# Two rows of gate and up weights to a partition, in seven slots of twice the size

**Profile.** One profiled execution on the slowest core, in us unless ns is written; L12 is line 12 of the kernel. 1 busy time (PEld: TensorE's weight loads), 2 busy tenths in 40 slices (PEclk: granted clock), 3 DMA queues, 4 the chain that ended last, 5 costly groups with the idle time before them and its releaser, 6 DMA issues.

```text
span 2390.0 us, 24196 instructions
## 1 busy us (share of the span) xinstructions
PE 1856.1 (78%) x10354; PEld 1029.6 (43%) x10354; DVE 532.6 (22%) x1143; ACT 287.4 (12%) x709; POOL 58.6 (2%) x97
## 2 busy tenths in 40 slices
PE   6999998999998999978766675766666666765665
PEld 3767785767785677544222221212121222221221
DVE  1244322244323337753000010000010000000001
ACT  1113211113221012311000000000000000000001
POOL 1000000000000200110000000000000000000000
PEclk9999999999999999998878887788787878887887
DMA  9743542444464341376999999999999999999996
GB/s 304 242 158 141 192 163 99 146 165 143 167 224 142 105 141 36 106 293 260 423 421 423 423 421 422 423 423 422 422 423 423 422 422 423 423 422 422 423 423 281
DMA packets 150034, 714.45 MB, mean 299 GB/s; under 512 B 11801, under 2 KB 16345, under 8 KB 96559
## 3 DMA queue, kind: packets, MB, share of 16 engines
q1 hardware_dynamic: 144064, 697.08, 72.7%
q10 hardware_dynamic: 3591, 9.92, 1.2%
q0 software_dynamic: 2272, 5.90, 1.1%
HBM read 709.05 MB, written 3.80 MB: 298 GB/s over the span
## 4 chain that ended last, share of the span: by engine, by line
PE 50%; DMA 41%; DVE 5%; ACT 1%; issue 1%; SPq 1%; POOL 0%; DVEq 0%; ACTq 0%
DMA arena<-in_w_up_dram 34%; PE banks L805 14%; PE banks L2460 6%; DMA arena<-in_w_down_dram 4%; PE banks L1677 4%; PE banks L895 3%; PE banks L1686 3%; PE banks L903 2%; DMA arena<-in_w_mods_dram 2%; PE banks L2489 2%; PE banks L810 2%; PE banks L2425 2%; PE banks L923 1%; PE banks L1719 1%; PE banks L951 1%
## 5 line engine op out<-in xcount | busy, mean ns | idle before, releaser
L2460 PE MATMUL banks<-arena 128*32 128x512 f32 (+2 forms) x3072 | 467.7, 737 | 291.0 <-DMA arena<-in_w_up_dram 286.6
L2460 PEld LDWEIGHTS banks<-arena 128*32 128x32 f32 x3072 | 127.4, 136 | 579.2 <-issue 574.2
L805 PE MATMUL banks<-arena 128*128 128x256 f32 x1536 | 344.7, 380 | 4.2 <-DMA arena<-in_w_in_dram 2.7
L805 PEld LDWEIGHTS banks<-arena 128*128 128x128 f32 x1536 | 286.7, 190 | 46.6 <-issue 4.4
L2489 PE MATMUL banks<-arena 128*32 128x512 f32 x1280 | 208.3, 789 | 119.1 <-DMA arena<-in_w_down_dram 79.2
L2489 PEld LDWEIGHTS banks<-arena 128*32 128x32 f32 x1280 | 46.3, 130 | 260.9 <-issue 259.5
L2585 DVE SCALAR_TENSOR_TENSOR arena<-arena,banks 64x512 f32<-64x512 f32 (+1 forms) x48 | 30.5, 635 | 568.1 <-ACT arena L2507 567.2
L2507 ACT ACTIVATE arena<-banks 64x512 f32<-64x512 f32 (+1 forms) x48 | 26.6, 555 | 832.5 <-PE banks L2460 825.6
L1677 PE MATMUL banks<-arena 128*128 128x256 f32 x512 | 118.9, 392 | 3.5 <-DVE arena L2048 1.9
L1677 PEld LDWEIGHTS banks<-arena 128*128 128x128 f32 x512 | 99.6, 197 | 19.0 <-issue 5.2
L2592 DVE COPY arena<-banks 128x512 f32<-128x512 f32 x16 | 11.1, 692 | 370.5 <-PE banks L2497 370.5
(11 more groups left out here) (330 smaller groups left out, 1667.7 us busy)
## 6 DMA issues: line engine op xcount, KB each, us to landing
arena<-in_w_gate_dram SPq DMA_DIRECT2D x128, 1376.0 KB, 30.1
arena<-in_w_up_dram SPq DMA_DIRECT2D x128, 1376.0 KB, 31.9
arena<-in_w_down_dram SPq DMA_DIRECT2D x160, 1024.0 KB, 30.5
arena<-in_w_in_dram SPq DMA_DIRECT2D x68, 1024.0 KB, 7.5
arena<-in_w_mods_dram SPq DMA_DIRECT2D x48, 1024.0 KB, 7.3
arena<-in_w_out_dram SPq DMA_DIRECT2D x12, 1024.0 KB, 5.3
arena<-in_w_down_dram SPq DMA_DIRECT2D x16, 512.0 KB, 21.8
arena<-in_w_o_swa_dram SPq DMA_DIRECT2D x4, 1024.0 KB, 10.9
```

The costliest lines, as they stand in the source:

```text
L805: mm = pe.matmul(b[:, i * S:i * S + S], w, rhs[:, kt, :], start=kt == 0, stop=kt == 7)
L2460: mm = pe.matmul(bank[pc][32 * g:32 * g + 32, 0:w_], xsT[:, kt, CAP * e4:CAP * e4 + CAP], (wg if g < 2 else wu)[:, c:c + w_], start=kt == ...
```

**Old kernel.**

| what | value |
|---|---|
| median of 3 runs | 2394.61 us |
| the profiled execution's own time | 2391.82 us |
| its span in the profile | 2390.0 us |
| TensorE busy | 1856.1 us (78%) |
| bytes read from HBM | 709.05 MB |
| transfers of gate and up weights | 256 of 1376 KB, 30.1 and 31.9 us from issue to landing |
| transfers of down weights | 160 of 1024 KB, 16 of 512 KB (and 16 of 256 KB) |
| mean granted TensorE clock | 0.883 of full speed |

**Computes.**

```python
def ec_moe(h, w_router, w_gate, w_up, w_down):
    bsz, n_tok, d = h.shape
    cap = EC_CAPACITY_FACTOR * n_tok // N_EXPERTS          # 32
    aff = jax.nn.softmax(jnp.einsum('btd,de->bte', h, w_router), axis=-1)
    gate, idx = lax.top_k(jnp.swapaxes(aff, 1, 2), cap)
    xs = jax.vmap(lambda hb, ib: hb[ib])(h, idx)
    hid = (jax.nn.silu(jnp.einsum('becd,edf->becf', xs, w_gate))
           * jnp.einsum('becd,edf->becf', xs, w_up))
    y = jnp.einsum('becf,efd->becd', hid, w_down) * gate[..., None]
    return scatter_add_over_tokens(y, idx)
...
x = x + gt2 * rms_norm_2(ec_moe(h2, ...), g_post2)         # h2 = modulate(rms_norm_2(x), sh2, sc2)
```

**Modification.** A slot becomes 5504 words to a partition and there are 7 of them. A gate or an up transfer moves 256 rows, two neighbouring rows (22,016 bytes) to a partition, so that one transfer has 2.8 MB; TensorE waits for one such pair of slots every second block of 128 channels. Expert 0 is different: each of its slots holds one row of gate and one of up side by side, in two transfers with rows of 11,008 bytes. The down weights keep transfers of 1 MB with rows of 8192 bytes, two in a slot; the short last pieces ride in the fourth and the fifth down slot of an expert, which are given back together at its end. Since channel 2p of a pair is on partition p of one block and 2p+1 on partition p of the next, everything else that is laid out by input channels in this block is taken two apart as well: the transposes, the gathered tokens, the router's weights, and two small vectors that are read again from HBM in eight transfers of single words.

```diff
--- before.py
+++ after.py
@@ -37,7 +37,7 @@
 NE, CAP, FF = 16, 32, 2752
 SLOT = 4 * 512
 RING = 6
-MRING = 13
+MRING = 7
 
 
 def layer_loads():
@@ -458,22 +458,24 @@
 LAST = 10 * P
 PIECE = [(0, 512), (512, 512), (1024, HALF - 1024)]
 GROUP = P // CAP
-MROW = FF
+MROW = 2 * FF
 
 
 def expert_loads():
 
-    loads, used, n = [], [], 0
+    loads, used = [], []
+    rows = 0
     for e in range(NE):
-        for kt in range(8):
-            n += kt < 7
-            for kind in ("gate", "up"):
-                loads.append((e, kind, kt))
-                used.append(n if kt < 7 else n + 1)
-        for i in range(11):
-            loads.append((e, "down", i))
-            n += i % 2 == 0 and i < 10
-            used.append(n if i < 10 else n + 1)
+        for n in range(8):
+            loads.append((e, "both", n) if e == 0 else (e, ("gate", "up")[n % 2], n // 2))
+            done = n < 7 if e == 0 else n < 6
+            if done and (e == 0 or n % 2 == 0):
+                rows += 1
+            used.append(("rows", rows) if done else ("gate_up", 3 * e + 3))
+        for n in range(5):
+            loads.append((e, "down", n))
+            rows += n < 3
+            used.append(("rows", rows) if n < 3 else ("down", e + 1))
     return loads, used
 
 
@@ -481,11 +483,19 @@
 
     total, full = [0] * MRING, []
     for n, (_, kind, i) in enumerate(loads):
-        total[n % MRING] += 32 if (kind, i) == ("down", 10) else 16
+        total[n % MRING] += 16 * PARTS(kind, i)
         full.append(total[n % MRING])
     return full
 
 
+def PARTS(kind, i):
+
+    if kind == "down":
+        return DOWN_PARTS[i]
+    return 2 if kind == "both" else 1
+
+
+DOWN_PARTS = (2, 2, 2, 3, 3)
 MLOADS, USED = expert_loads()
 FULL = slots_full(MLOADS)
 MLOAD_OF = {x: n for n, x in enumerate(MLOADS)}
@@ -1557,9 +1567,9 @@
         nm2, dn2, rd2 = sm2[:, 148:151], sm2[:, 151:154], sm2[:, 154:157]
         dec = small[:, 8:136].rearrange("p (d h c) -> p d h c", d=2, h=4)
 
-        mslot = [at(12288 + MROW * i, MROW) for i in range(4)] + [at(b2 + 5120 + MROW * i, MROW) for i in range(3)]
-        mslot += [at(MROW * i, MROW) for i in range(4)] + [at(e0, MROW), at(b2 + D, MROW)]
-        assert len(mslot) == MRING
+        mslot = [at(q0, MROW), at(q0 + MROW, MROW), at(b2 + 3678, MROW), at(b2 + 3678 + MROW, MROW), at(0, MROW), at(MROW, MROW),
+                 at(e0 + 782, MROW)]
+        assert len(mslot) == MRING and b2 + 3678 + 2 * MROW <= e0 - 162 and e0 + 782 + MROW <= 53200 - 35
 
         def part(base, *sizes):
             out_ = []
@@ -1568,14 +1578,16 @@
                 base += n
             return out_
 
-        OH, xsT = part(12288 + 4 * MROW, 2 * NE * CAP, 8 * P)
-        hidT, GT = part(4 * MROW, 12 * 64, 2 * S)
-        PA, mask, count, aff, vals = part(b2 + D + MROW, 2 * S, S, S, 2 * NE, CAP)
-        affT, affW = part(b2 + 5120 + 3 * MROW, S, S)
+        OH, xsT = part(q0 + 2 * MROW, 2 * NE * CAP, 8 * P)
+        hidT, GT = part(2 * MROW, 12 * 64, 2 * S)
+        hid, mask, count = part(b2 + D, HALF, S, S)
+        PA, aff, vals = part(b2 + D + 2048, 2 * S, 2 * NE, CAP)
+        affT, affW = part(e0, S, S)
         aff = view(aff, 2, NE)
 
         own2, oa2 = Signal(sem("vector_step_2")), Signal(sem("scalar_step_2"))
         nab_in = sem("window_bias_in")
+        vec2_in = sem("paired_vectors_in")
         row3_in, wr_in = sem("gate_rows_3_in"), sem("router_weights_in")
         sq2, ms2, rs2 = Signal(sem("squares_2")), Signal(sem("mean_square_2")), Signal(sem("inverse_root_2"))
         xn2 = Signal(sem("normalised_2"))
@@ -1646,8 +1658,8 @@
                 elif kind == "modT2":
                     pe.wait_ge(reader(JOB2["mod", n]), taken(L2, JOB2["mod", n]))
                     for i in range(4):
-                        c = 512 * (n % 2) + i * P
-                        mm = pe.transpose(b[:, i * P:i * P + P], mrow2[:, c:c + P], ident)
+                        c = 512 * (n % 2) + i // 2 * 2 * P + i % 2
+                        mm = pe.transpose(b[:, i * P:i * P + P], mrow2[:, c:c + 2 * P - 1:2], ident)
                 elif kind in ("gate2", "gate3"):
                     pe.wait_ge(gate_sum.sem, gate_sum.at(L2, n + (1 if kind == "gate2" else 3)))
                     acc = mrow2 if kind == "gate2" else acc2
@@ -1838,7 +1850,8 @@
                 pe.wait_ge(xd2.sem, xd2.at(0, t + 1))
                 for hf in range(2):
                     for i in range(4):
-                        mm = pe.transpose((*SB, *OT)[2 * t + hf][:, i * P:i * P + P], xv[:, t, (4 * hf + i) * P:(4 * hf + i) * P + P], ident)
+                        c = 512 * hf + i // 2 * 2 * P + i % 2
+                        mm = pe.transpose((*SB, *OT)[2 * t + hf][:, i * P:i * P + P], xv[:, t, c:c + 2 * P - 1:2], ident)
                     mm.then_inc(xt_done.sem, xt_done.up())
                 pe.wait_ge(xt_scalar.sem, xt_scalar.at(0, t + 1))
                 pe.wait_ge(xt_vector.sem, xt_vector.at(0, t + 1))
@@ -1905,6 +1918,12 @@
                         nc.scalar.activation(dst, view(b, 2, S), ACT.Exp, scale=-1.0).then_inc(reader(j), 1)
                     elif kind == "gh":
                         out_job(j, GHv[:, n, :], b, ACT.Tanh, scale=0.5)
+                if t == 4:
+                    for a, b in ((VV["gpre2"][0], VV["gpre2"][1]), (VV["bsh2"][0], VV["bsc2"][1])):
+                        for hf in range(2):
+                            for j in range(2):
+                                src = A["vecs"][:, a:b].rearrange("(p j) (b h) -> h j p b", j=2, h=2)[hf, j]
+                                act.dma_start(vv[64 * hf:64 * hf + 64, a + j:b:2], src, allow_slow_non_contiguous=True).then_inc(vec2_in, 16)
 
             for d in range(2):
                 act.wait_ge(lf2.sem, lf2.at(0, d + 1))
@@ -1940,7 +1959,7 @@
                             act.wait_ge(job_done.sem, made(L2, JOB2["kv", 2 * (h - 2) + 1]))
                         nc.scalar.copy(KTb[h % 2][:, 512 * d:512 * d + 512], bank2(j)).then_inc(reader(j), 1)
                     if h == 0:
-                        act.dma_start(wr, A["w_router_2"][0].rearrange("(k p) e -> p k e", p=P)).then_inc(wr_in, 16)
+                        act.dma_start(view(mrow[:, 512:640], 4, 2 * NE), A["w_router_2"][0].rearrange("(b p j) e -> p b (j e)", p=P, j=2)).then_inc(wr_in, 16)
                         act.dma_start(xn[:, 0:D], A["b_mod_2"][:, 5 * D:6 * D].to_broadcast([P, D])).then_inc(row3_in, 16)
                 if h >= 1:
                     for kind, n in SCAN_MODS[h - 1]:
@@ -2227,6 +2246,7 @@
 
             dve.wait_ge(reader(JOB2["modT2", 2]), taken(L2, JOB2["modT2", 2]))
             dve.wait_ge(reader(JOB2["modT2", 3]), taken(L2, JOB2["modT2", 3]))
+            dve.wait_ge(vec2_in, 128)
             nc.vector.tensor_tensor(AB2[:, 0:8], mcv[:, 0:8, 1], V("bsh2"), ALU.add)
             nc.vector.tensor_tensor(AB2[:, 8:16], mcv[:, 8:16, 1], V("bsc2"), ALU.add).then_inc(own2.sem, own2.up())
             dve.wait_ge(own2.sem, own2.last())
@@ -2317,7 +2337,6 @@
             router_share(1)
 
 
-        hid = at(e0 + MROW, HALF)
         Y = G1
         OH = view(OH, 2, NE * CAP)
         xsT, GT, hTv3 = view(xsT, 8, P), view(GT, 2, S), view(hidT, 12, 64)
@@ -2345,30 +2364,37 @@
             for n, (e, kind, i) in enumerate(MLOADS):
                 if n == 0:
                     sp.wait_ge(in2.sem, in2.at(0, 2 * HG_H))
+                elif n == 3:
+                    sp.wait_ge(job_done.sem, made(L2, JOB2["oT", 1]))
+                elif n == 4:
+                    sp.wait_ge(job_done.sem, made(L2, JOB2["wo2", 3]))
                 elif n == 6:
-                    sp.wait_ge(job_done.sem, made(L2, JOB2["oT", 1]))
-                elif n == 7:
-                    sp.wait_ge(job_done.sem, made(L2, JOB2["wo2", 3]))
-                elif n == 11:
                     sp.wait_ge(wsq.sem, wsq.at(0, 4))
-                elif n == 12:
                     sp.wait_ge(routed.sem, routed.at(0, 2))
                 elif n >= MRING:
-                    sp.wait_ge(rows_used.sem, USED[n - MRING])
+                    reader_of, count_of = USED[n - MRING]
+                    used = {"rows": rows_used, "gate_up": gu_done, "down": dn_done}[reader_of]
+                    sp.wait_ge(used.sem, used.at(0, count_of))
                 s_ = n % MRING
                 if kind == "down":
-                    w_ = A["w_down_2"][0, e]
-                    if i < 10:
-                        hf, i2 = divmod(i, 5)
+                    w_, slot = A["w_down_2"][0, e], mslot[s_]
+                    for k in range(2):
+                        hf, i2 = divmod(2 * i + k, 5)
                         r0 = hf * HALF + 2 * P * i2
-                        sp.dma_start(mslot[s_][:, 0:2 * D], w_[r0:r0 + 2 * P, :].rearrange("(p k) c -> p (k c)", k=2)).then_inc(moe_full[s_], 16)
-                    else:
-                        sp.dma_start(mslot[s_][:, 0:D], w_[LAST:HALF, :]).then_inc(moe_full[s_], 16)
```

(43 more changed lines are left out.)

**Predicted.** DMA transfers were taken to set the time from about 1130 us to the end. 2394.6 - 17 (rate) - 3.3 (start) + 1.8 (end) + 1 (small transfers, strided reads) = 2377 us, range 2367 to 2391.

**Outcome.** The edit hardly moved the run time (-0.38%).

The changed kernel took 2385.19 us (median of 8 runs, 2382.93 to 2389.96), the kernel before 2394.50 us in the same comparison (8 runs, 2392.24 to 2398.25). The ratio is 0.9962, with a 95% interval of 0.9952 to 0.9972: 9 us faster, with 7 to 11 us in the interval. 2377 us was forecast.

A forecast was written before the change was run, and what follows sets the result against it.

The forecast's parts named there:

- What bounds the stage: From about 1130 us to the end, transfers set the time: all 16 DMA engines busy, so the sum is of DMA time.
- The rate: Gate/up of experts 1 to 15: 64 fewer packets an expert at an estimated 18 ns, about 1.1 us each, 17 us saved.
- The start: Before TensorE returns its first slot: seven double slots hold 1.4 MB more ahead of the queue's gap, 3.3 us saved.
- The end: Last down products: TensorE now waits for the whole slot instead of starting with 0.75 MB under way, 1.8 us lost.
- The small transfers and strided reads: Word-by-word vector loads and strided reads, earlier and under TensorE's work: 1 us allowed as lost.
- The slower way out: Rate gains nothing and first release is delayed, ending near 2398 us; chances given: within 0.2% 0.11, slower 0.06.
- a later first release: At the start, strided weight loads in the gather and small transfers delay it by 3 to 6 us more than prefetch gives.

**Why the prediction was right in direction, and its main term twice too large.**

**The main cause.** The kernel is 9 us faster mainly because a DMA engine moves the gate and up weights in packets of 22,016 bytes instead of 11,008. The rate of those phases went from 424 to 430 GB/s. With the same slots and short rows, in two transfers, the kernel took 2394.8 us instead of 2385.2; with short rows in one transfer (the two rows of a partition taken from 128 rows apart) it took 2392.0 us. In the expert stage alone the long row is worth 8.0 and 7.4 us by these two runs, and 9.1 and 8.4 us from the first expert matmul to the last weight packet. With long rows and twice as many transfers (even, then odd partitions) the stage took 1252.4 us, the same as the changed kernel. Loading 1.4 MB more ahead gave another 3 us, and a later end took as much back.

**What bounds the stage: right.** The forecast said that only transfer time counts from 1130 us on. TensorE was idle more and the kernel was faster, and 1.4 MB loaded later cost their transfer time.

**The rate: right mechanism, size off.** This is the step that failed: the longer rows were to save 1.1 us in each of 15 experts, 17 us in all, and they saved 7.4 to 8.0 us of the stage (8.4 to 9.1 of the transfers). The forecast got the rate of the down phase as a remainder, the stage's mean of 421 GB/s less gate and up at 424, which comes to 416; a window of 12 us read 416 too, and it made 18 ns a packet of the difference. Both figures were low for reasons other than the packets of the down weights. The mean ran to 2370 us, and in its last 10 us the queue was running dry; up to 2350 us it is 422:

```profile
2360.00:2370.00 10.00, 5.21 (x32) 1.23 (x32) 0.00 (x0) 0.00 (x0) 0.00 (x0) 0.83 0.70 289
1170.00:2350.00 1180.00, 763.17 (x4993) 263.01 (x4993) 86.89 (x155) 53.64 (x143) 0.00 (x0) 0.80 1.01 422
```

With 422 the same remainder gives 0.8 us an expert and 11 us in all. The window of 12 us lay at the end of a down phase and held the short last pieces (packets of 4096 and 2048 bytes) and some of the next gate and up weights. Windows of 20 us inside down phases have 420 to 422; with 421 the sum (2 x 11.27 MB / 421 less 22.54 MB / 424) gives 0.4 us an expert and 6 us in all. A difference of two nearly equal rates carries the error of both: 1 GB/s in the stage's mean moves the term by 6 us.

The packets' own times come nearer: two of 418.1 ns less one of 822.7 is 13.5 ns (417.4 ns, the packet of the run with two transfers of short rows, gives 12.1), and 64 packets in 15 experts would be 12 to 13 us. That is an upper bound, as the records of neighbouring packets overlap a little. Between 1200 and 2300 us the weight queue's packets add up to 100.9% of the engines' time before (100.9% too in the run with two transfers of short rows) and to 100.6% after, columns packets, MB, share:

```profile
q1 hardware_dynamic: 55474, 463.93, 100.9%
q1 hardware_dynamic: 40033, 467.95, 100.6%
```

0.3% of 1200 us is 3.6 us, and 12 to 13 us less 3.6 are the 8 to 9 measured.

**The start: right.** 3.3 us were forecast for the 1.4 MB that fit in ahead of the pause. Taking them out cost 3.9 us in the medians, 3.0 in the stage and 3.2 up to the last weight packet.

**The end: right, with a clock on top.** 1.8 us were forecast as lost, since TensorE now waits for the whole last slot. The last 16 down products began 1.3 us ahead of the last weight packet's end before and begin 0.5 us behind it now: 1.8 us. But from that packet to the end the changed kernel needs 17.4 us and the old one 14.6, which is 2.8 more. The other 1.0 us is the clock: from the first of these products to the scatter it takes 7.1 us instead of 6.2, at a granted clock of 0.59 of full speed instead of 0.72 (partly at 1.2 GHz, partly at 2.4). In the two runs with short rows, which wait for the whole slot too, that clock was 0.70 and 0.72 and the end took 16.3 and 16.4 us. This is why the stage shows 8.0 and 7.4 us for the long row and the transfers 9.1 and 8.4. A separate signal for the last half megabyte gave back 2.3 us of the stage, 1.2 by the earlier start and about 1 by the clock (0.72).

**The small transfers and strided reads: 1 us allowed, none found.** In the stretch that holds them, from the first transfer of the block's context to the first expert matmul, the two kernels took 427.6 and 426.9 us. The eight new transfers of single words were issued there by ScalarE, at 899 to 905 us. The gather, whose operand is now read two apart, took 6.39 us where it took 6.38.

**The slower way out**, near 2398 us, had two halves. One was that the 8 GB/s between 424 and 416 come only from the short last pieces, or that rows are cut into smaller packets, so that the rate gains nothing. The records hold packets of 22,016 bytes and the rate did gain; but without the short pieces only 2 to 4 of the 8 GB/s were left, so this half named what was wrong with the main term. The other, a later first release, did not happen: the pause took 17.2 us where it had taken 17.6.

**What the terms add up to.** From the first expert matmul to the last weight packet the changed kernel takes 13.4 us less: 8.4 to 9.1 for the row and 3.2 for the prefetch, which leaves 1 to 2 us. The end takes 2.8 back, and the stage is 10.6 us shorter. The forecast of 17.6 us against 9.3 measured in the medians was thus too large by about what the term of the row was. The remainder shows where the packets are as before, too: with two transfers of short rows that stretch is 4.3 us shorter than in the old kernel, of which 3.2 are the prefetch. It was not taken apart. Nor was the start of the stage, 4.3 us later in the changed kernel's profile and 1.5 to 7.9 later in those of its variants; as the stretch from 700 us on is equal in length, it lies in code that the change leaves alone, and the one profile of the old kernel is of an execution 2.7 us below that kernel's median.

**What to carry to other kernels.**

In a stage whose 16 DMA engines never pause, double the bytes that lie together on both sides of a transfer, rather than the bytes of a transfer; expect little when the rows are long already (1.4% of the rate from 11 to 22 KB here, 0.3 to 0.4% of the kernel). Take the cost of a packet from the packets' own times or from whole phases, not from one short window, and not as a remainder of a mean that takes in the end of the queue; and count separately what is loaded ahead of the first pause and what TensorE still has to do after the last landing, since they came through one to one here (3.2 us for the 3.3 of the prefetch, 1.8 for the 1.8 of the last wait). Don't split a large transfer by lower and upper half of the partitions: it cost 933 us here, and the even and the odd partitions cost nothing that shows.

**What the runs showed of the hardware.**

- A transfer of 64 neighbouring partitions, alternating between the lower and the upper half, took a packet of 22,016 bytes from 823 to 1630 ns, and the stage from 426 to 240 GB/s. Transfers of 64 partitions taken as the even and the odd ones had packets of 822 ns, and gate and up ran at 430 GB/s. The Trainium skill (SBUF — State Buffer, "Can I just issue two DMAs to hit both halves?") says: "The only way to hit all 16 ports is one transfer spanning all 128 partitions." The run with even and odd partitions differs: it was enough there that the 64 of a transfer lie spread over all 128.
- The full queue did not notice the number of transfers here: 16 instead of 8 an expert for gate and up left the stage at 1252.4 us. What it noticed is the packet: 314 ns for 8192 bytes, 418 for 11,008 and 823 for 22,016, which is close to 27.2 bytes a nanosecond and engine, with an estimated 13 ns more for each packet. The Trainium skill (DMA: Bandwidth & Descriptors, "Why small descriptors are slow (HBM only)") names a fixed overhead for each packet of about 3 cycles; the trace has such a part too, and its 13 ns are the number to use for packets of this size.
